# Expert weights, early token scaling and filler matmuls in a two-layer hybrid diffusion step

### What does this kernel compute?

```python
def expert_choice_ffn(h, w_router, w_gate, w_up, w_down):   # context (128 tokens) and latent (512 tokens) apart
    aff = softmax(xs @ w_router)
    gates, idx = lax.top_k(aff.T, cap)          # 16 experts; cap 16 for context, 64 for latent
    xe = xs[idx]
    hid = silu(xe @ w_gate) * (xe @ w_up)       # 1024 -> 1024, f32
    ye = (hid @ w_down) * gates
    out = zeros_like(xs).at[idx].add(ye)
# before it: h2 = rmsnorm(x) * (1 + sc2) + sh2 ; after it: x = x + g2 * out
```

### What does the change do?

The two down parts of each expert after the first are issued by ScalarE, on its own DMA queue, after the same waits; SyncE issues the rest. Of the second expert's gate and up parts, two are issued before the first gather and two after it has landed. VectorE multiplies an expert's turned tokens by `amp2` as soon as they are turned, in their own place (`xq`), and only the addition that writes `xe` waits for the gate and up products; for the second expert this addition comes before the product with up. TensorE runs 14 products of 128x320 into a bank that nobody reads before it waits for the top-k, and 11 more before it waits for the first gather.

```diff
--- before.py
+++ after.py
@@ -493,11 +493,6 @@
                         sp.wait_ge(gu_used.sem, 4 * after + (j + 1))
                         expert_part(E, j, other)
 
-                def down_parts(E):
-                    for j in range(2):
-                        sp.wait_ge(dn_used.sem, 2 * E + j)
-                        expert_part(E, 4 + j)
-
                 def states_and_keys_out():
                     sp.wait_ge(hf_ev.sem, hf_ev.at(l, 1))
                     for r in range(2):
@@ -537,31 +532,25 @@
                 sp.wait_ge(lg_ps.sem, lg_ps.at(l, 2))
                 first = l * EXP
                 for j in range(4):
+                    if j == 2:
+                        sp.wait_ge(gathered.sem, gathered.at(l, 1))
                     expert_part(first + 1, j, True)
                 gate_up_parts(first + 2, False, first)
                 gate_up_parts(first + 3, True, first + 1)
                 with sp.Fori(0, 5) as i:
                     E = first + 2 * i
-                    down_parts(E + 1)
                     gate_up_parts(E + 4, False, E + 2)
-                    down_parts(E + 2)
                     gate_up_parts(E + 5, True, E + 3)
-                down_parts(first + 11)
                 gate_up_parts(first + 14, False, first + 12)
-                down_parts(first + 12)
                 if l + 1 < LAYERS:
                     sp.wait_ge(col_rdy.sem, col_rdy.at(l, 1))
                     vectors(l + 1)
                     for i in range(2):
                         sp.wait_ge(gu_used.sem, 4 * (first + 13) + i + 1)
                         first_modulation(l + 1, (i,))
-                down_parts(first + 13)
                 gate_up_parts(first + 15, False, first + 14)
                 if l + 1 < LAYERS:
-                    sp.wait_ge(gu_used.sem, 4 * (first + 14))
                     first_modulation(l + 1, (2, 3))
-                down_parts(first + 14)
-                down_parts(first + 15)
             sp.wait_ge(x_copied, 32)
             sp.wait_ge(stored.sem, stored.at(LAYERS, 0))
             sp.wait_ge(kv_out.sem, kv_out.at(LAYERS, 0))
@@ -1095,10 +1084,18 @@
                         o = 2048 + (s * KD + j) * P
                         last = nc.tensor.transpose(PS[:, o:o + P], mod[:, 40 + j, s:s + 1].to_broadcast([P, P]), ident[:, :])
                 last.then_inc(g2_ps.sem, 1)
+                def kept_busy(n):
+
+                    for _ in range(n):
+                        mm(PS[:, 1536:1536 + NT * HD], ones[:, :], ropes[:, :, :], start=True, stop=True)
+
+                pe.wait_ge(rope_in, 16)
+                kept_busy(14)
                 pe.wait_ge(top_rdy.sem, top_rdy.at(l, 1))
                 for i in range(2):
                     last = nc.tensor.transpose(PS[0:SLOT, 1024 + i * P:1024 + (i + 1) * P], top[:, i, :], ident[:, :])
                 last.then_inc(col_ps.sem, 1)
+                kept_busy(11)
 
                 pe.wait_ge(col_rdy.sem, col_rdy.at(l, 1))
                 pe.wait_ge(g2_rdy.sem, g2_rdy.at(l, 1))
@@ -1384,9 +1381,19 @@
                     A(g2x[:, st, :], PS[PAD:P, 3072 - 1024 * st + MAIN:3072 - 1024 * st + D], ACT.Copy)
                 A(g2r[CAP_L:SLOT, :], PS[CAP_L:SLOT, 2048:3072], ACT.Copy).then_inc(g2_rdy.sem, 1)
 
+                def down_parts(E):
+
+                    for j in range(2):
+                        act.wait_ge(dn_used.sem, 2 * E + j)
+                        act.dma_start(arena[:, (4 + j) * 4096:(5 + j) * 4096],
+                                      w_exp[bass.ds(E, 1), (4 + j) * P:(5 + j) * P, :].rearrange("a p n -> (a p) n")
+                                      ).then_inc(ewd_in[j].sem, 16)
+
                 silu_gate(l * EXP)
                 with act.Fori(1, EXP) as e:
-                    silu_gate(l * EXP + e)
+                    E = l * EXP + e
+                    silu_gate(E)
+                    down_parts(E)
 
 
         @block.vector
@@ -1443,20 +1450,26 @@
 
                 dve.wait_ge(xT_ps.sem, xT_ps.at(l, 1))
                 scaled(ch, xT_view)
+                shifted_in(xT_view)
 
             def scaled(ch, place):
 
-                for i, (m, op) in enumerate(((amp2[:, :, :], ALU.mult), (mod[:, 24:32, :], ALU.add))):
-                    for st, a, w in ((1, 0, CAP_L), (0, CAP_L, CAP_C)):
-                        v = m[:, :, st:st + 1].rearrange("p (b j) s -> p b j s", b=2).broadcast_to([P, 2, 4, w])
-                        rows = place[:, :, :, a:a + w]
-                        out = xe[:, :, a:a + w].rearrange("p (b j) s -> p b j s", b=2) if i else rows
-                        ins = V.tensor_tensor(out, rows, v, op)
-                    if i == 0:
-                        ch.link(ins)
+                for st, a, w in ((1, 0, CAP_L), (0, CAP_L, CAP_C)):
+                    v = amp2[:, :, st:st + 1].rearrange("p (b j) s -> p b j s", b=2).broadcast_to([P, 2, 4, w])
+                    ins = V.tensor_tensor(place[:, :, :, a:a + w], place[:, :, :, a:a + w], v, ALU.mult)
+                ch.link(ins)
+
+            def shifted_in(place):
+
+                for st, a, w in ((1, 0, CAP_L), (0, CAP_L, CAP_C)):
+                    v = mod[:, 24:32, st:st + 1].rearrange("p (b j) s -> p b j s", b=2).broadcast_to([P, 2, 4, w])
+                    out = xe[:, :, a:a + w].rearrange("p (b j) s -> p b j s", b=2)
+                    ins = V.tensor_tensor(out, place[:, :, :, a:a + w], v, ALU.add)
                 ins.then_inc(xe_rdy.sem, 1)
 
-            def tokens_turned(l, e):
+            xq_view = xq.rearrange("p (b j) s -> p b j s", b=2)
+
+            def tokens_turned(ch, l, e):
 
                 dve.wait_ge(gathered.sem, (l * (EXP + 1) + e) * 16 + 16)
                 dve.wait_ge(xe_rdy.sem, l * (EXP + 1) + e)
@@ -1465,11 +1478,13 @@
                         ins = V.transpose(xq[GRP * q:GRP * (q + 1), :, GRP * g:GRP * (g + 1)],
                                           xg_rows[GRP * g:GRP * (g + 1), :, GRP * q:GRP * (q + 1)])
                 ins.then_inc(xq_rdy.sem, 1)
-
-            def tokens_in(ch, l, e):
-
                 dve.wait_ge(xq_rdy.sem, l * EXP + e)
-                scaled(ch, xq.rearrange("p (b j) s -> p b j s", b=2))
+                scaled(ch, xq_view)
+
+            def tokens_in(E):
+
+                dve.wait_ge(gu_used.sem, 4 * E + 4)
+                shifted_in(xq_view)
 
             def times_up(E):
                 dve.wait_ge(sg_rdy.sem, E + 1)
@@ -1917,19 +1932,19 @@
                 column(first, l, 0, 1, idx_g[:, :], idx_rdy)
                 first_tokens(first, l)
                 column(first, l, 1, 1, idx_g[:, :], idx_rdy)
-                tokens_turned(l, 1)
+                tokens_turned(first, l, 1)
                 column(first, l, 2, 1, idx_g[:, :], idx_rdy)
+                tokens_in(l * EXP)
                 times_up(l * EXP)
-                tokens_in(first, l, 1)
                 hidden_turned(l * EXP)
                 first.end()
                 with dve.Fori(1, EXP) as e:
                     E = l * EXP + e
                     loop.start(l * (EXP - 1) + e - 1)
-                    tokens_turned(l, e + 1)
+                    tokens_turned(loop, l, e + 1)
                     column(loop, l, e + 2, 1, idx_g[:, :], idx_rdy)
                     times_up(E)
-                    tokens_in(loop, l, e + 1)
+                    tokens_in(E)
                     hidden_turned(E)
                     rows_out(l, e - 1, E - 1)
                     loop.end()
```

### What does the profiler show before the change?

How to read it: one execution, slowest core, us unless ns; L and a number is a source line. 1 busy time by engine, 2 the same in 40 slices (tenths; PEclk the granted TensorE clock), 3 DMA queues, 4 the chain that set the end, 5 groups by cost and what they waited for, 6 DMA issues and landing times. The chain is left out here.

```text
span 1926.2 us, 33652 instructions
## 1 busy us (share of the span) xinstructions
PE 1780.2 (92%) x14502; PEld 932.3 (48%) x14502; DVE 815.3 (42%) x1746; ACT 316.3 (16%) x680; POOL 200.5 (10%) x275
## 2 busy tenths in 40 slices
PE   5999989966999999999989999999399999999996
PEld 2455655432465563434445666554225655543443
DVE  2235876253242424242343558843424342424241
ACT  2123643120000000000032246421100000000000
POOL 1004200000000001000010231000000000000000
PEclk9999999987999999999999999999699999999998
DMA  9760021357999999999895301131789999999993
GB/s 386 297 229 1 1 107 60 138 242 264 393 399 397 403 402 404 404 407 403 351 341 201 122 1 46 61 145 75 292 311 397 397 405 398 404 403 405 381 362 102
DMA packets 56213, 526.68 MB, mean 273 GB/s; under 512 B 12047, under 2 KB 13695, under 8 KB 26143
## 3 DMA queue, kind: packets, MB, share of 16 engines
q1 hardware_dynamic: 49134, 501.44, 64.6%
q0 software_dynamic: 6336, 21.63, 4.6%
q10 hardware_dynamic: 672, 2.62, 0.4%
HBM read 503.91 MB, written 24.38 MB: 274 GB/s over the span
## 5 line engine op out<-in xcount | busy, mean ns | idle before, releaser
L654 PE MATMUL PS<-arena,xe 128*32 128x512 f32 x3456 | 379.4, 597 | 3.8 <-DVE xe L1454 3.8
L654 PE MATMUL PS<-ada,xe 128*32 128x512 f32 x2688 | 296.6, 599 | 7.5 <-DVE xe L1454 7.5
L670 PE MATMUL PS<-arena,hdT 128*32 128x512 f32 x1536 | 268.3, 598 | 20.9 <-DMA arena<-w_exp 17.0
L672 PE MATMUL PS<-arena,hdT 128*32 128x256 f32 x1024 | 265.8, 382 | 0.0
L654 PEld LDWEIGHTS PS<-arena,xe 128*32 128x32 f32 x3456 | 156.8, 111 | 214.4 <-issue 187.1
L654 PEld LDWEIGHTS PS<-ada,xe 128*32 128x32 f32 x2688 | 124.1, 111 | 172.0 <-issue 134.6
L1476 DVE TENSOR_TENSOR RA<-RA,PS 128x768 f32<-128x768 f32 x32 | 30.5, 954 | 400.8 <-ACT RA L1171 400.8
L1171 ACT ACTIVATE RA<-PS 128x768 f32<-128x768 f32 x32 | 25.9, 810 | 1003.5 <-PE PS L654 1003.5
L714 PE MATMUL PS<-arena,RB 128*128 128x512 f32 (+1 forms) x480 | 183.4, 530 | 0.0
L1465 DVE STREAM_TRANSPOSE RA<-RA 32x256 f32<-32x256 f32 x384 | 167.0, 435 | 15.3 <-DMA RA<-normed_rows,idx_g 9.5
L675 PE MATMUL PS<-arena,hdT 128*32 128x256 f32 x1536 | 157.2, 381 | 0.0
(11 more groups left out here) (291 smaller groups left out, 1809.0 us busy)
## 6 DMA issues: line engine op xcount, KB each, us to landing
arena<-w_exp SPq DMA_DIRECT2D x136, 2048.0 KB, 17.4
ada<-w_exp SPq DMA_DIRECT2D x56, 2048.0 KB, 20.9
arena<-ada_rest SPq DMA_DIRECT2D x16, 2048.0 KB, 8.2
ada<-ada_first SPq DMA_DIRECT2D x8, 2048.0 KB, 25.4
arena<-w_in SPq DMA_DIRECT2D x4, 2048.0 KB, 10.5
arena<-w_out SPq DMA_DIRECT2D x2, 4096.0 KB, 13.5
arena<-w_in SPq DMA_DIRECT2D x4, 1536.0 KB, 21.9
RC<-x_res SPq DMA_DIRECT2D x2, 2560.0 KB, 10.7
```

Source lines behind the costliest of these rows:

```text
L654: last = mm(PS[GRP * q:GRP * (q + 1), g * 512:(g + 1) * 512], xe[:, k, GRP * g:GRP * (g + 1)], w[:, q, :], start=(k == 0), stop=(k == KD - ...
L670: mm(PS[GRP * q:GRP * (q + 1), 1536:2048], tok(q), w[:, 0:512], start=first, **flags)
L672: mm(PS[96:P, 1536 + grp * REST:1536 + (grp + 1) * REST], tok(grp), w[:, MAIN:D], start=first and grp == 0, **flags)
```

### How long did it take before?

| | before |
|---|---|
| timed median | 1924.24 us |
| profiled execution | 1927.94 us, span 1926.2 us |
| TensorE busy | 1780.2 us, 92% of the span |
| VectorE, ScalarE, GpSimd busy | 815.3, 316.3, 200.5 us |
| DMA | 526.68 MB, mean 273 GB/s |
| SyncE's queue (q1) | 501.44 MB |
| waits of the down products (L670) for weights, both layers | 17.0 us |
| waits of gate and up products for `xe` (L1454), both layers | 7.5 us |
| nine records of 128x512 products at full clock (L1056, from 399.55 us) | 4.03 us |

### What was expected?

The prediction took the expert stages as between two near-equal limits, TensorE almost without a gap and DMA at about 400 GB/s. Stage starts, 27 us, plus down weights, 8 us, summed to 35 us, so 1889 us, range 1879 to 1904.

### Did it help?

Change in run time: -1.7%.

The kernel after takes 1892.37 us (median of 4 runs, 1889.44 to 1893.74) against 1924.05 us before (4 runs on the same chip): 31.7 us less, ratio 0.9833, 95% interval 0.9816 to 0.985. So the two traces differ by 38.5 us and not by 31.7.

A forecast was written before the change was run, and what follows sets the result against it.

The forecast's parts named there:

- the start of the stages: Up to the second expert's products: earlier gather, clock and shorter wait for `xe`, 13.3 us per layer, 27 for both.
- Start of a stage: First gather of each expert stage: with 4 MB held back, used near 436.8 us, about 6.3 us saved per layer.
- Clock at the first expert: First expert's products and the transposes before: fillers keep the clock up, saving some 1.5 us and about 1 us per layer.
- Second expert: Second expert's wait for `xe`, 3.7 us: falls to 2.0, 1.7 saved, and another 2.8 us from the clock staying up.
- Down weights: Waits for down weights, 17.0 us in all: on their own queue they share the bandwidth; 8 us taken as saved.
- The strongest way to the other side: Gather no earlier, half-clock fillers delay top-k transposes 5 us a layer, gate and up parts late: 1935 us; slower: chance 0.02.

### Why was the prediction right in the sum and wrong in its terms?

The forecast was 1889 us, range 1879 to 1904; measured 1892.4 us. The 31.7 us have two main causes, and each was taken away by itself. With the down weights put back on SyncE's queue the kernel lost 13.9 us of the gain, and with that move alone it gained 15.6 us. With the second expert's preload again issued whole before the first gather it lost 12.9 us. With the multiplication of the tokens by `amp2` put back behind the product with up it lost 5.4 us, and without the fillers nothing that can be measured. These four sum to 32.2 us, close to the whole, each with an interval of some us.

**The sum came out by two errors that cancel.** The forecast gave 27 us to the start of the stages and 8 us to the own queue for the down weights. In the traces the starts gave 22.9 us and the rest of the stages 12.8 us. The timed runs lean the same way: the kernel with everything but the own queue gained 18.3 us, and the own queue was worth 13.9 us on top of that and 15.6 us alone. That the total fits within 4 us is in part luck.

**Start of a stage: right.** The forecast said that the first gather waits behind the preload and, with half of it held back, would be used near 436.8 us, 4.2 us after its issue; it counted 6.3 us for this, where its own two times give 6.5. The gather is used 4.2 us after its issue instead of 10.7. To the first expert's products the start got shorter by 7.3 and 7.7 us. With the preload undivided the gather was used 10.7 and 10.5 us after its issue, and the start was 6.8 and 7.8 us longer again.

**Clock at the first expert: wrong.** The forecast had fillers, products that nobody reads, run until the top-k and the first gather were ready. It gave 2.5 us per layer: 1.5 from the first products, because fillers would keep the clock at 2.4 GHz, and 1 from the transposes. The transposes gave 0.8 us (1.30 to 0.75, 0.65 to 0.42). The first products took 22.4 us after and 22.2 before in the first layer, 22.5 and 23.1 in the second: nothing in one, 0.6 us in the other. The failed step is that fillers which last until the gather lands were taken to cover the products. Between them lie the 0.75 us of transposes and the 1.91 us in which VectorE scales the tokens, a pause that the kernel before had too and that the forecast left out. At its end the granted clock went from 0.99 to 0.50, that is to 1.2 GHz. With three more fillers in that pause the same products took 20.81 us in both layers. But then the second expert's took 22.50 us in both, where they had taken 20.81, so nothing was won and that kernel's time was the same within its interval.

**Second expert: right in kind, the clock's part somewhat large.** Its wait for `xe` was to get shorter by the early multiplication: 1.7 us off the wait and 2.8 us from the clock. The wait went from 3.75 to 2.11 us. The products went from 23.34 to 20.81 us in the second layer, 2.5 us, and by 1.7 us in the first. With the scaling put back behind the product with up, both came back together, 3.3 us a layer, and the kernel took 5.4 us more, a figure with a wide interval. Whether the clock falls behind the 2.1 us pause that is left is not settled by its length: it did in three of the ten stages traced with it, and in all six with the pause of 3.7 us.

These three were to give 13.3 us per layer; from the start of the stage to the end of the second expert's gate and up products the traces show 10.4 and 12.5 us (86.4 to 76.0 us, 87.5 to 75.0 us). The deficit is mostly the clock at the first expert.

**Down weights: right in kind, the term too small.** The forecast took 8 of the 17 us of waits as saved, as TensorE would run ahead of the weight stream and the last expert's single place would still bind. The waits themselves bear this out: those of the down products fell to 1.7 us, and 7.6 us of new ones appeared at the gate and up products of the first layer's last expert, 7.7 us saved. But the own queue was worth 13.9 to 15.6 us of kernel time. The term was measured against the waits of before. With the rest of the change and a shared queue the waits for down weights were 22.8 us, so there the own queue took 13.5 us of waits away, and alone it took 9.5 us of waits and 15.6 us of time: the waits cost more than their own length. In the second layer, where each wait before made an expert's step 1.6 to 1.9 us longer, the time from the end of the second expert's gate and up products to the end of the last expert's fell by 8.6 us, for 7.0 us of waits. In the first layer that stretch got 2.1 us longer, and 7.4 us were won behind it.

Where the first layer lost time: all of the new waits lie between 880 and 930 us. TensorE's products with their waits, and the clock behind the longest of them, in the kernel after:

```profile
895.08 5.36 PE L643 MATMUL PS<-arena,xe 128*32 128x512 f32 x48 [1.24 <-DMA arena<-w_exp]
904.87 7.87 PE L643 MATMUL PS<-arena,xe 128*32 128x512 f32 x48 [4.44 <-DMA arena<-w_exp]
```

```profile
905.00:910.00 5.00, 5.00 (x26) 1.06 (x28) 0.00 (x0) 0.00 (x0) 0.00 (x0) 0.50 1.02 383
```

The last two experts of a layer use the same place for gate and up, so the last one's parts can only be issued while the one before is computed. In the first layer 8 MB of the next layer's modulation weights are asked for around them. In the second layer nothing is, and there the kernel after has no wait for weights at all (7.0 us before). From the start of the second last expert's gate and up products to the end of the last one's it is 63.0 us after in the first layer, 51.8 us before. With the shared queue and everything else of the change it is 51.8 us, with the own queue alone 63.8 us: the own queue makes this stretch 11 us longer in the first layer, 7.6 us by the waits and some 2.5 us because 48 records behind the 4.4 us wait ran at a granted clock of 0.50 and took 7.87 instead of 5.36 us. That the modulation weights are the reason, and not the split of the bandwidth alone, was not tried.

Behind the last expert's gate and up products the own queue gives back. From their end to the reload of `x_res`, which opens the next layer, it is 29.8 us before and 22.5 us after; with the down weights put back on SyncE's queue it is 29.2 us, with the own queue alone 20.7 us. TensorE before, and its stretch behind that wait:

```profile
940.24 0.63 PE L670 MATMUL PS<-arena,hdT 128*32 128x512 f32 x3 [3.19 <-DMA arena<-w_exp]
```

```profile
940.00:945.00 5.00, 4.76 (x45) 2.86 (x49) 0.62 (x2) 0.00 (x0) 0.00 (x0) 0.66 0.50 213
```

The 3.2 us wait for down weights and the lower clock behind it are gone there, and the last but one scatter, which the reload waits for, landed sooner after its issue (about 7.7 instead of 9.9 us); it writes an expert's result rows into `x_res`.

Why an own queue helps when the DMA engines already move 400 GB/s: both orders move the same bytes, but the need is not in that order. Late in a stage, gate and up parts are loaded for an expert whose place in the order of TensorE's work comes after the down products that wait. In one queue a part took 27 us to land, whichever it was, and the down products took 11.7 to 12.0 instead of 10.1 us per expert late in the stage, most of the difference waiting. On its own queue a down part takes 14.2 us, and the gate and up parts on SyncE's queue take 37 to 39 us, for which TensorE had no wait except at the end of the first layer. The Trainium skill, page "DMA: Bandwidth & Descriptors", section "Queues, rings and completion order", says that each DMA engine goes round robin between the queue rows with work; the 14.2 us of the down parts and the 37 to 39 us of the others, where all took 27, agree with that. The same page, section "Issuing engines are not separate DMA queues", says that issuing from several engines only saves the time of the issue; here the measured 15.6 us differ from it, and the measurement decides, as the 27 and 14.2 us are both counted from the issue on.

**The strongest way to the other side** was that the gather lands no sooner and fillers at half clock delay the top-k by 5 us. The 14 fillers took 7.70 us and ended 2.7 us before the top-k. Half-clock fillers do occur, in a smaller size: in the kernel with three more of them the 11 in front of the gather took 7.33 and 7.54 us instead of 6.09, and with the down weights back on SyncE's queue 7.72 us in the first layer. There the gather was used 4.7 to 5.1 us after its issue and not 4.2.

**How the traces add up.** In the profiled pair the first stage gives 15.7 us: 10.4 at its start, 2.1 lost up to the last expert's gate and up products, 7.4 behind them. The second stage's 20.0 us are 12.5 at its start, 8.6 from there to the end of the last expert's gate and up products, and 1.1 lost behind them. Another 3.6 us come before any changed instruction, 0.7 are lost between the stages. How much of the 7.4 us is the wait, the clock and the scatter was not tried one by one; that they come from the own queue is shown by the two kernels with and without it.

### What carries over to other kernels?

When a stream of weights keeps the DMA engines full, look at which wait ends last and how long a part takes to land before calling the kernel bound by bytes: parts with a near deadline belong on a queue of their own, apart from those that are loaded far ahead. Look then at what the others pay: where a part has little time between its issue and its use, as at the end of a layer here, the split can make it late. Hold back whatever preload is not needed at once while a small, latency-bound transfer such as a first gather is on the path. Fillers were worth nothing measurable here. Those that stopped before a thin piece of work and a short pause did not reach the products, and those that covered that pause only moved the slow products behind the next one. Look at the products of the next steps too before counting such a gain, and keep fillers short enough at half clock not to hold up what they wait beside.

When a forecast's total fits, check its terms one by one: here one was too large and one too small by about as much. A wait for weights costs more than its own length when a lower clock and later transfers follow it.

### What did the runs show that was not expected?

A pause of 2.7 us after 7.7 us of fillers left the granted clock at 1.00. The 3.1 us before the first products, with 0.75 us of transposes in them, ended at 0.50. The 2.1 us pause ahead of the second expert lowered the clock to 0.53 in one stage of the kernel without fillers and left the products at their full-clock 20.81 us in the other; in the kernel with three more fillers it lowered it in both stages (0.59 behind it in the second). So one look at one stage doesn't tell what such a pause costs.

Issuing the down parts, a third of the expert weights, from another engine changed where TensorE waits and not how fast the DMA engines run: 393 to 407 GB/s before and 395 to 410 after, in the middle of the first stage (slices 11 to 19).
